# Hybrid decoder layer on eight cores: four raw weight buffers in the second stage, its levels 14 steps apart, its query transfers later, and the attention gate's two units computed there

## The chip, the cores and the metric

One Trainium2 chip, eight NeuronCores, one launch. Each core runs the same program on its own rotated copy of the input. The time is device microseconds of the slowest core. Engines: TensorE (PE, with its weight loads as PEld), VectorE (DVE), ScalarE (ACT), GpSimd (POOL) and SyncE (SP), which here only issues transfers.

## The reference, cut to what matters

Sequence 2048, model width 1024, float32, depth 1. Three causal mixers run on the same modulated, normalised input h.

```python
h = standardize(x) * (1 + scale) + shift
proj = h @ w_in                       # 9216 columns: 36 blocks of 256
# A: stick-breaking attention, 8 heads x 64
beta = sigmoid(q_a . k_a / 8); a[t,s] = beta[t,s] * prod_{s<j<t} (1 - beta[t,j]); o_a = a @ v_a
y_a = o_a * silu(z_a)
# B: HGRN2, 4 heads x 128
f = lb + (1 - lb) * sigmoid(f_b); S_t = diag(f_t) S_{t-1} + (1 - f_t) i_t^T; o_b = S_t^T silu(q_b)
y_b = rmsnorm(o_b) * w * silu(z_b)
# C: gated causal convolution, 3 taps
y_c = post_c * conv(pre_c * u_c, w) * silu(z_c)
merged = sigmoid(g_a) * (y_a @ W_a) + sigmoid(g_b) * (y_b @ W_b) + sigmoid(g_c) * (y_c @ W_c)
out = standardize(alpha * x + (1 + gate) * (merged @ w_out)) * ln_g + ln_b
```

`z_a`, the attention's gate, is what the change moves.

## The kernel before, in words

Each core owns 256 of the 2048 positions. All weights lie in memory as units of 1 MB: 128 partitions x 2048 floats, which stand for 1024 rows by 256 columns (`U_QA` to `U_OUT`, L48 to L52). Float32 products are made in three passes: each operand is split into a high and a low part, and `three_passes` (L79) multiplies high by high, high by low and low by high. So each unit goes through the same chain, in two pieces of 512 KB: SP loads the piece into a raw buffer, ACT copies it rounded into `w_hi` (`split_high`, L67), then DVE (piece 0) or POOL (piece 1) subtracts into `w_lo` (`split_low`, L73). `w_hi` and `w_lo` have two buffers each, one per unit; `raw` has two buffers, one per piece, so a piece may be loaded only when the low part of the unit before it is done.

Three stages follow each other, each with its own semaphores and a barrier between them.

1. `prefix` computes h, the keys, values, forget gates and inputs of all positions. It is not touched. It leaves the raw weights of units 0 and 1 of the next stage.
2. `mixers` (L759) computes 14 units for the core's own positions (`B_UNITS`, L92), 16 steps each; a step is one block of 128 rows by 128 columns in three passes, and TensorE runs all 224 steps in order. Unit i's bank is `acc[i % 2]`. Between the steps, at places written out by hand (`H_DIAG` to `H_MEAN`, L754 to L756), the recurrence B is woven in: products of the diagonal at step 40, then seven levels 12 steps apart, 16 products each, that double the covered distance, then the turned ends (136), the chunk's state (142), the outputs (152) and the mean squares (160). Between two levels DVE makes two operands (`k_left`, `q_right`), POOL joins `suf`, DVE joins `f` and takes the level's scores, POOL adds them. DVE, ACT and POOL walk the same step numbers: at step 1 of a unit they take the unit before it and split the unit after it. ACT's order holds the sigmoids, the copies of the query units, the square of the outputs at `H_OUT` + 4, and the transfers of the queries into the attention's layout (`move_queries`, eight of 128 KB for each query unit, issued on ACT's queue at step 8 of the unit after it). Stage two also loads head 0's keys and values, from SP between the weights. The last thing is y_c: after unit 13 (`U_POST + 1`) DVE multiplies, ACT copies the high part and DVE makes the low part, and only then the stage ends.
3. `attention_and_output` (L1268) computes attention in 64 slots (8 heads x 4 key blocks x 2 query blocks): scores on TensorE, two sigmoids on ACT, a scan on DVE, a product on POOL, a turn on TensorE, high and low parts on ACT and DVE, and the product with the values. TensorE fills each slot with steps of units of its own (`C_UNITS`, L93): the two of z_a, gates, branches, output. `steps_until` (L1252) sets how many: 8 before the first slot (`BEFORE`), up to step 232 (`WOVEN`) by the last, up to branch A's first step in eight more slots (`TAIL`), then eight a slot. `loaded` (L1336) counts which load a split waits for. At the start SP loads unit 1 (unit 0 is there), and ACT's queue begins with the two splits of unit 1, ahead of the first sigmoids.

```python
B_UNITS = [U_QB, U_QB + 1, U_ZB, U_ZB + 1, U_PRE, U_U, U_ZC, U_POST, U_QA, U_QA + 1, U_PRE + 1, U_U + 1, U_ZC + 1, U_POST + 1]
H_DIAG = 2 * STEPS + 8
H_LEVEL = [H_DIAG + 12 * (n + 1) for n in range(NL)]
H_TURN, H_STATE, H_OUT, H_MEAN = (H_LEVEL[-1] + n for n in (12, 18, 28, 36))
WOVEN = 232
```

Of the kernel before, what the change touches and what calls it, by code (L numbers as in the profile page):

```python
# [91 lines left out]
B_UNITS = [U_QB, U_QB + 1, U_ZB, U_ZB + 1, U_PRE, U_U, U_ZC, U_POST, U_QA, U_QA + 1, U_PRE + 1, U_U + 1, U_ZC + 1, U_POST + 1]  # L92
C_UNITS = ([U_ZA, U_ZA + 1] + [U_GATE + 4 + i for i in range(4)] + [U_BRANCH + 2, U_BRANCH + 3]  # L93
# [661 lines left out]
H_LEVEL = [H_DIAG + 12 * (n + 1) for n in range(NL)]  # L755
H_TURN, H_STATE, H_OUT, H_MEAN = (H_LEVEL[-1] + n for n in (12, 18, 28, 36))  # L756


def mixers(nc, sem, g, w, par, w_all, scr):  # L759

    with ExitStack() as ctx:
# [18 lines left out]
        ones, eps, tables = sb("ones", [P, P]), sb("eps", [P, 1]), sb("tables", [P, 1])  # L780
        taps, norm_w = sb("taps", [P, TAPS, WB]), sb("norm_w", [P, 1])
# [4 lines left out]
        ho_hi, ho_lo, y_bc = g["ho_hi"], g["ho_lo"], g["y_bc"]  # L786

        par_loaded, hg_loaded = s_("par_loaded"), s_("hg_loaded")
        w_loaded, w_hi_done, w_lo_done = [s_(f"w_loaded{i}") for i in range(2)], s_("w_hi_done"), [s_(f"w_lo_done{i}") for i in range(2)]
# [20 lines left out]
        SIGMOIDS = [U_QB, U_QB + 1, U_ZB, U_ZB + 1, U_ZC, U_ZC + 1]  # L810
        position = B_UNITS.index

        @block.sync
        def _(sp):
            def load_piece(j):
                after(sp, w_lo_done[j % 2], j // 2 - 1)
                cols = slice((j % 2) * PIECE, (j % 2 + 1) * PIECE)
                unit = (B_UNITS + C_UNITS[:1])[j // 2]
                sp.dma_start(w["raw"][j % 2][:], w_all[unit, :, cols]).then_inc(w_loaded[j % 2], 16)
# [7 lines left out]
            for j in range(6, 2 * len(B_UNITS) + 2):  # L827
# [8 lines left out]
            sp.wait_ge(kv_loaded, 64)  # L836

# [82 lines left out]
        def _(act):  # L920
            def split(i):
                for piece in range(2):
                    j = 2 * i + piece
                    after(act, w_loaded[j % 2], 16 * (j // 2 - 1))
                    after(act, unit_done, i - 1)
                    split_high(nc, w, piece, i, piece).then_inc(w_hi_done, 1)
# [28 lines left out]
            for n in range(B_STEPS + STEPS):  # L955
# [29 lines left out]
            act.wait_ge(unit_taken, position(U_POST + 1) + 1)  # L985
            high_y(1, yc, slice(2, WB))
# [3 lines left out]
        def _(dve):  # L990
# [17 lines left out]
            def take(i):  # L1008
# [7 lines left out]
                elif unit in (U_ZB, U_ZB + 1):  # L1016
                    silu(i, zb[:, two, :])
                elif unit in (U_QA, U_QA + 1):
# [6 lines left out]
                elif unit in (U_U, U_U + 1):  # L1025
# [6 lines left out]
                    convolve(n)  # L1032
# [48 lines left out]
            def split(i):  # L1081
                dve.wait_ge(w_hi_done, 2 * (i - 1) + 1)
                split_low(w, 0, i, 0, nc.vector).then_inc(w_lo_done[0], 1)
# [3 lines left out]
            for n in range(B_STEPS + STEPS):  # L1087
# [40 lines left out]


            dve.wait_ge(y_hi_done, 3)  # L1130
            nc.vector.tensor_tensor(y_bc[:, 3, 2:WB, :], yc[:, 2:WB, :], y_bc[:, 2, 2:WB, :].bitcast(F32), ALU.subtract).then_inc(y_end_done, 1)
# [110 lines left out]
WOVEN = 232  # L1242
# [624 lines left out]
```

## Time and profile before

| | |
|---|---|
| three runs | 843.01, 846.42, 846.88 us; median 846.42 |
| profiled execution | 849.45 us; span of its slowest core, core 3, 847.7 us |
| spans of the other cores | 830.3 to 841.6 us |
| mean granted clock | 0.965 (core 3) to 0.976 |
| TensorE busy, core 3 | 760.7 us (90%) |
| DVE, ACT, POOL busy | 438.3, 319.8, 277.8 us |
| memory | 111.53 MB moved, mean 132 GB/s |
| `w_hi` copy of a piece, ACT | 1.06 us, 86 times |
| `w_lo` of a piece, POOL; DVE | 2.4 us, 38 times; 1.2 us where nothing holds it |
| sigmoid of a unit, ACT; product or copy of a unit's bank, DVE | 0.60 us; 0.69 us |
| stage two, core 3 | first product at 460.1, first product of stage three at 587.8 us |

Times are microseconds from the core's first instruction unless marked ns. A row of the timeline has its start, its duration, the engine, the line, the operation, output<-inputs and, in brackets, how long the engine idled before it and what ended that idling. ACTq and SPq are the engines' instruction queues issuing transfers. The granted clock is a share of full speed (2.4 GHz); 0.5 is 1.2 GHz.

### The profile page before, as it was taken

The page shows a single profiled execution, that of the slowest core. Times are in us where ns is not written, and L with a number is a line of the kernel's source. Part 1 is how long each engine was busy: PE and PEld are TensorE (multiplying, and loading weights), DVE is VectorE, ACT ScalarE, POOL GpSimd, SP SyncE. Part 2 cuts the span into 40 slices and gives each one's busy share as a digit, 9 for nine tenths or more (in the row PEclk, how much of TensorE's full clock was granted, in tenths as well). Part 3 has the DMA queues.
Part 4 walks back from the last instruction along what each step waited for, and adds up shares of the span by engine and source line. Part 5 has one row for each costly group of instructions (what it writes and reads, how often), then busy time and mean ns, then how long its engine had stood idle before and what let it go on. Part 6 is the DMA issues. An engine that isn't in the chain of part 4 may idle for free. (4 is left out here: it accounts for less than half of the span.)

```text
span 847.7 us, 13558 instructions; the slowest of 8 cores (830.3 to 847.7 us)
## 1 busy us (share of the span) xinstructions
PE 760.7 (90%) x5472; PEld 716.1 (84%) x5472; DVE 438.3 (52%) x623; ACT 319.8 (38%) x513; POOL 277.8 (33%) x272
## 2 busy tenths in 40 slices
PE   1579699999999999999999989886999999999785
PEld 1457588999999889988998989876899999999784
DVE  4786555233324330033200488465787888785476
ACT  3315226322112131211311322242777778775331
POOL 0342013110002120112202675423566776785111
PEclk9979799999999999999999989998999999999998
DMA  8773742774422020010202436683876578723661
GB/s 234 248 236 77 198 174 77 200 245 148 164 88 88 1 63 1 2 63 0 63 1 69 132 103 170 166 198 85 200 198 175 143 191 216 197 75 119 182 222 50
DMA packets 52846, 111.53 MB, mean 132 GB/s; under 512 B 4912, under 2 KB 26416, under 8 KB 51760
## 3 DMA queue, kind: packets, MB, share of 16 engines
q1 hardware_dynamic: 38960, 90.74, 37.6%
q10 hardware_dynamic: 13824, 19.93, 7.5%
q8 instruction: 43, 0.70, 0.4%
q14 instruction: 19, 0.16, 0.1%
HBM read 89.68 MB, written 18.87 MB: 128 GB/s over the span
## 5 line engine op out<-in xcount | busy, mean ns | idle before, releaser
L76 POOL TENSOR_TENSOR w_lo<-w_raw,w_hi 128x1024 fp32r<-128x1024 f32 x38 | 93.0, 2449 | 239.5 <-ACT w_hi L70 239.4
L70 ACT ACTIVATE w_hi<-w_raw 128x1024 fp32r<-128x1024 f32 x86 | 90.0, 1058 | 104.1 <-DMA w_raw<-in_w_all 75.7
L84 PE MATMUL a_acc<-w_hi,a_hp_hi 128*128 128x256 f32 x448 | 128.9, 288 | 0.0
L84 PE MATMUL a_acc<-w_hi,a_hp_lo 128*128 128x256 f32 x448 | 126.7, 283 | 0.0
L84 PE MATMUL a_acc<-w_lo,a_hp_hi 128*128 128x256 f32 x448 | 126.6, 283 | 0.0
L84 PE MATMUL a_acc<-a_hp_hi,w_hi 128*128 128x512 f32 (+1 forms) x256 | 101.2, 395 | 5.7 <-POOL a_hp_lo L705 5.7
L84 PE MATMUL a_acc<-a_hp_lo,w_hi 128*128 128x512 f32 (+1 forms) x256 | 96.9, 378 | 0.0
L84 PE MATMUL a_acc<-a_hp_hi,w_lo 128*128 128x512 f32 (+1 forms) x256 | 96.6, 377 | 0.0
L76 DVE TENSOR_TENSOR w_lo<-w_raw,w_hi 128x1024 fp32r<-128x1024 f32 x48 | 69.5, 1451 | 39.6 <-ACT w_hi L70 39.5
L1763 POOL TENSOR_TENSOR c_hit<-c_hit,c_left 128x512 f32<-128x512 f32 (+1 forms) x64 | 74.2, 1161 | 45.6 <-DVE c_left L1628 43.7
L84 PEld LDWEIGHTS a_acc<-w_hi,a_hp_hi 128*128 128x128 f32 x448 | 84.8, 189 | 0.2 <-DVE a_ev L594 0.2
L84 PEld LDWEIGHTS a_acc<-w_hi,a_hp_lo 128*128 128x128 f32 x448 | 84.7, 189 | 0.0
L84 PEld LDWEIGHTS a_acc<-w_lo,a_hp_hi 128*128 128x128 f32 x448 | 84.7, 189 | 0.0
L1628 DVE TENSOR_TENSOR_SCAN c_left<-c_z,c_left,c_hit 128x512 f32<-128x512 f32 x48 | 61.5, 1280 | 21.1 <-ACT c_z L1534 19.0
L84 PE MATMUL c_acc<-ho_hi,w_hi 128*128 128x256 f32 x224 | 64.9, 290 | 7.2 <-PEq L1813 6.1
L84 PE MATMUL b_acc<-ho_hi,w_hi 128*128 128x256 f32 (+1 forms) x224 | 66.6, 297 | 4.5 <-POOL w_lo L76 2.7
L84 PE MATMUL c_acc<-ho_lo,w_hi 128*128 128x256 f32 x224 | 64.6, 288 | 0.0
L84 PE MATMUL c_acc<-ho_hi,w_lo 128*128 128x256 f32 x224 | 64.5, 288 | 0.0
L84 PE MATMUL b_acc<-ho_hi,w_lo 128*128 128x256 f32 (+1 forms) x224 | 64.5, 288 | 0.0
L84 PE MATMUL b_acc<-ho_lo,w_hi 128*128 128x256 f32 (+1 forms) x224 | 64.4, 288 | 0.0
L84 PEld LDWEIGHTS a_acc<-a_hp_hi,w_hi 128*128 128x128 f32 x256 | 50.2, 196 | 14.2 <-issue 5.5
L84 PEld LDWEIGHTS a_acc<-a_hp_hi,w_lo 128*128 128x128 f32 x256 | 50.1, 196 | 9.3
(240 smaller groups left out, 1817.9 us busy)
## 6 DMA issues: line engine op xcount, KB each, us to landing
w_raw<-in_w_all SPq DMA_DIRECT2D x86, 512.0 KB, 4.9
a_arena<-in_x SPq DMA_DIRECT2D x16, 512.0 KB, 7.9
values<-a_ev ACTq DMA_DIRECT2D x32, 256.0 KB, 2.4
keys<-a_ev ACTq DMA_DIRECT2D x24, 256.0 KB, 3.4
a_ev<-in_w_mod SPq DMA_DIRECT2D x11, 512.0 KB, 5.7
a_arena<-in_w_mod SPq DMA_DIRECT2D x8, 512.0 KB, 4.5
k_hl<-keys SPq DMA_DIRECT2D x8, 512.0 KB, 8.9
c_k_hl<-keys SPq DMA_DIRECT2D x8, 512.0 KB, 8.5
```

The lines of the kernel that those rows point to most:

```text
L70: return nc.scalar.activation(w["hi"][unit % 2][:, cols], w["raw"][place][:], ACT.Copy)
L76: return engine.tensor_tensor(w["lo"][unit % 2][:, cols], w["raw"][place][:], w["hi"][unit % 2][:, cols].bitcast(F32), ALU.subtract)
L84: mm = nc.tensor.matmul(out, a, b, start=start and n == 0, stop=stop and n == 2)
L1628: nc.vector.tensor_tensor_scan(to[:, 0:width][:, ::-1], miss[:, 0:width][:, ::-1], hit[u % HITS][:, 0:width][:, ::-1], start, ALU.mult, AL ...
L1763: nc.gpsimd.tensor_tensor(hit[u % HITS][:, 0:width], hit[u % HITS][:, 0:width], to[:, 1:width + 1], ALU.mult).then_inc(a_done, 1)
```

## The change

It has four parts. Stage two gets a second pair of raw buffers (`even_raw`): even units use it, odd units the old pair, so a piece waits for the low part of two units back, and stage two now loads units 0 and 1 of stage three. The levels are 14 steps apart, and the mean squares come 10 steps after the outputs, not 8. The query transfers of the first query unit are issued two steps after the kT copy (`H_TURN + 6`), those of the second two steps after the square (`H_OUT + 6`). The convolutions move from the end of unit `U_U`'s take to step 9 of the unit after. The two units of z_a become stage two's last, with the sigmoid and the product as for other gates; `za` moves to a tile that both stages see; y_c's high and low parts come inside the first of them. Stage three loses these 32 steps; `WOVEN` is 216. With this the special places are steps 54 to 138 for the levels, 150, 156, 166 and 176; stage two has 256 steps.

```diff
-B_UNITS = [..., U_ZC + 1, U_POST + 1]
-C_UNITS = ([U_ZA, U_ZA + 1] + [U_GATE + 4 + i for i in range(4)] + [U_BRANCH + 2, U_BRANCH + 3]
+B_UNITS = [..., U_ZC + 1, U_POST + 1,
+           U_ZA, U_ZA + 1]
+C_UNITS = ([U_GATE + 4 + i for i in range(4)] + [U_BRANCH + 2, U_BRANCH + 3]
...
-H_LEVEL = [H_DIAG + 12 * (n + 1) for n in range(NL)]
-H_TURN, H_STATE, H_OUT, H_MEAN = (H_LEVEL[-1] + n for n in (12, 18, 28, 36))
+H_LEVEL = [H_DIAG + 14 * (n + 1) for n in range(NL)]
+H_TURN, H_STATE, H_OUT, H_MEAN = (H_LEVEL[-1] + n for n in (12, 18, 28, 38))
...
+        even_raw = dict(w, raw=[sb(f"raw{i}", [P, PIECE]) for i in range(2)])
...
+        def raw_of(i):
+            return w if i % 2 else even_raw
...
             def load_piece(j):
-                after(sp, w_lo_done[j % 2], j // 2 - 1)
-                cols = slice((j % 2) * PIECE, (j % 2 + 1) * PIECE)
-                unit = (B_UNITS + C_UNITS[:1])[j // 2]
-                sp.dma_start(w["raw"][j % 2][:], w_all[unit, :, cols]).then_inc(w_loaded[j % 2], 16)
+                i, piece = divmod(j, 2)
+                after(sp, w_lo_done[piece], i - 2)
+                cols = slice(piece * PIECE, (piece + 1) * PIECE)
+                unit = (B_UNITS + C_UNITS[:2])[i]
+                sp.dma_start(raw_of(i)["raw"][piece][:], w_all[unit, :, cols]).then_inc(w_loaded[j % 4], 16)
...
             sp.wait_ge(kv_loaded, 64)
+            for piece in range(2):
+                sp.wait_ge(w_loaded[2 + piece], 16 * (len(B_UNITS) // 2))
...
-                if r == 8 and i - 1 in (position(U_QA), position(U_QA + 1)):
-                    move_queries(B_UNITS[i - 1] - U_QA)
...
+                if n in (H_TURN + 6, H_OUT + 6):
+                    move_queries((H_TURN + 6, H_OUT + 6).index(n))
...
-            act.wait_ge(unit_taken, position(U_POST + 1) + 1)
-            high_y(1, yc, slice(2, WB))
+                if n == STEPS * (position(U_POST + 1) + 1) + 4:
+                    act.wait_ge(unit_taken, position(U_POST + 1) + 1)
+                    high_y(1, yc, slice(2, WB))
...
+                elif unit in (U_ZA, U_ZA + 1):
+                    silu(i, za[:, two, :])
...
-                    convolve(n)
...
+                if r == 9 and i and B_UNITS[(i - 1) % len(B_UNITS)] in (U_U, U_U + 1):
+                    convolve(B_UNITS[i - 1] - U_U)
...
-            dve.wait_ge(y_hi_done, 3)
-            nc.vector.tensor_tensor(y_bc[:, 3, 2:WB, :], yc[:, 2:WB, :], ...
+                if n == STEPS * (position(U_POST + 1) + 1) + 8:
+                    dve.wait_ge(y_hi_done, 3)
+                    nc.vector.tensor_tensor(y_bc[:, 3, 2:WB, :], yc[:, 2:WB, :], ...
...
-WOVEN = 232
+WOVEN = 216
...
-            same = [u for u in range(1, i + 1) if (u in PREFETCHED) == (i in PREFETCHED)]
+            same = [u for u in range(2, i + 1) if (u in PREFETCHED) == (i in PREFETCHED)]
...
-            for j in range(2, 6):
-                load_piece(*divmod(j, 2))
+            for piece in range(2):
+                load_piece(2, piece)
...
             def split(i, piece):
-                act.wait_ge(*loaded(i, piece))
+                after(act, *loaded(i, piece))
...
-                if kind == "z":
-                    act.wait_ge(bank_done, n + 1)
-                    nc.scalar.activation(za[:, 2 * (arg - U_ZA):2 * (arg - U_ZA) + 2, :], acc[n % 2][:], ACT.Sigmoid).then_inc(z_sig, 1)
...
-                if kind == "z":
-                    dve.wait_ge(z_sig, BANK_OF["z"].index(n) + 1)
-                    cols = slice(2 * (arg - U_ZA), 2 * (arg - U_ZA) + 2)
-                    nc.vector.tensor_tensor(za[:, cols, :], bank[:], za[:, cols, :], ALU.mult).then_inc(by_dve, 1)
```

## Rows read from the trace of the kernel before

**Rows 1.** Spans of the cores: from first to last instruction, mean granted TensorE clock.
```profile
core 3: 847.7 us, clock 0.965
```
**Rows 2.** Busy time by stretch, core 3: us, engines (instructions), PEclk, DMA share, GB/s.
```profile
604.00:780.00 176.00, 173.91 (x1354) 167.22 (x1354) 139.42 (x152) 131.55 (x234) 124.66 (x128) 1.00 0.65 168
...
460.00:468.00 8.00, 7.86 (x53) 7.89 (x54) 1.23 (x1) 2.35 (x3) 6.42 (x7) 0.79 0.78 252
...
492.00:508.00 16.00, 12.00 (x79) 11.82 (x77) 14.90 (x14) 3.07 (x3) 10.07 (x7) 0.79 0.26 85
548.00:556.00 8.00, 4.27 (x11) 2.23 (x11) 3.11 (x3) 2.57 (x3) 1.11 (x1) 0.79 1.01 240
...
588.00:604.00 16.00, 14.01 (x77) 13.43 (x78) 6.86 (x11) 6.93 (x12) 6.25 (x8) 0.73 0.56 138
```
**Rows 3.** Waits from 455 to 604 us, core 3: us in total, times, longest.
```profile
PE c_acc L84 <- PEq L1813: 6.1, 1, 6.1
...
PE b_s L868 <- DVE b_k_left L1060: 5.5, 2, 4.0
...
PE b_s L901 <- ACT b_sq L971: 3.7, 1, 3.7
...
PE b_acc L84 <- POOL w_lo L76: 2.7, 2, 1.4
...
PE c_z L1427 <- DVE c_left L1628: 2.0, 1, 2.0
```
**Rows 4.** ACT's timeline, and how the weights' transfers of stage two landed.
```profile
486.34 1.06 ACT L70 ACTIVATE w_hi<-w_raw 128x1024 fp32r<-128x1024 f32 x1 [3.97 <-DMA w_raw<-in_w_all]
...
DMA to landing us min/median/max: 3.3/4.6/8.0
```
**Rows 5.** The chain that ended last: start, us, what.
```profile
772.92 2.50 PE c_acc L84 x21
```
**Rows 6.** Timelines of ACT and TensorE around the first query transfers.
```profile
545.61 1.33 ACTq L948 DMA_DIRECT2D q_hl<-b_q_parts  x2
...
550.87 1.02 ACT L971 ACTIVATE b_sq<-b_m 128x1024 f32<-128x1024 f32 x1 [4.21 <-issue]
...
541.64 0.38 PE L893 MATMUL b_m<-b_scores,b_v 128*128 128x128 f32 x2
...
545.13 0.36 PE L84 MATMUL b_acc<-ho_hi,w_hi 128*128 128x256 f32 x1
```
**Rows 7.** Timelines of POOL and DVE where both work on SBUF.
```profile
494.53 2.64 POOL L76 TENSOR_TENSOR w_lo<-w_raw,w_hi 128x1024 fp32r<-128x1024 f32 x1 [1.84 <-ACT w_hi L70]
...
494.90 2.82 DVE L1060 TENSOR_TENSOR b_k_left<-b_k,b_suf 128x512 f32<-128x512 f32 x1
...
501.34 0.69 DVE L1060 TENSOR_TENSOR b_k_left<-b_k,b_suf 128x512 f32<-128x512 f32 x1
...
584.20 2.42 DVE L1131 TENSOR_TENSOR y_bc<-b_yc,y_bc 128x512 fp32r<-128x512 f32 x1 [1.73 <-ACT y_bc L952]
```
**Rows 8.** Timelines of TensorE, POOL and DVE: a level's products and its joins.
```profile
482.06 1.89 PE L868 MATMUL b_s<-b_q_right,b_k_left 128*128 128x64 f32 x16
...
489.90 1.52 POOL L1152 TENSOR_TENSOR b_suf<-b_suf,b_f 128x512 f32<-128x512 f32 x1
...
499.49 1.76 DVE L1071 TENSOR_TENSOR b_f<-b_f 128x512 f32<-128x512 f32 x1 [0.56 <-POOL b_suf L1152]
```
**Rows 9.** TensorE's timeline: scores of attention slots 0 and 63.
```profile
593.06 0.49 PE L1427 MATMUL c_z<-k_hl,q_hl 128*128 128x384 f32 x1
...
766.54 0.39 PE L1427 MATMUL c_z<-c_k_hl,q_hl 128*128 128x512 f32 x1
```
**Rows 10.** Waits from 745 to 820 us, core 3.
```profile
PE c_acc L84 <- DVE w_lo L76: 4.6, 2, 3.4
```
**Rows 11.** Busy time by stretch: core 3, then core 6.
```profile
460.00:588.00 128.00, 109.25 (x849) 105.92 (x850) 80.80 (x90) 41.36 (x45) 68.51 (x59) 0.94 0.53 149
...
460.00:588.00 128.00, 107.32 (x813) 103.64 (x813) 80.28 (x92) 39.76 (x44) 63.34 (x53) 0.91 0.51 140
```

More of the change, by code:

```diff
@@ L785, in mixers @@
         ident, mask, state = (g[n] for n in ("ident", "mask", "state"))
-        ho_hi, ho_lo, y_bc = g["ho_hi"], g["ho_lo"], g["y_bc"]
+        ho_hi, ho_lo, y_bc, za = g["ho_hi"], g["ho_lo"], g["y_bc"], g["za"]
         par_loaded, hg_loaded = s_("par_loaded"), s_("hg_loaded")
-        w_loaded, w_hi_done, w_lo_done = [s_(f"w_loaded{i}") for i in range(2)], s_("w_hi_done"), [s_(f"w_lo_done{i}") for i in range(2)]
+        w_loaded, w_hi_done, w_lo_done = [s_(f"w_loaded{i}") for i in range(4)], s_("w_hi_done"), [s_(f"w_lo_done{i}") for i in range(2)]
         unit_done, sig_done, q_hi_done, unit_taken = s_("unit_done"), s_("sig_done"), s_("q_hi_done"), s_("unit_taken")
@@ L809, in mixers @@
         CONV_STEPS = 2 * TAPS + 1
-        SIGMOIDS = [U_QB, U_QB + 1, U_ZB, U_ZB + 1, U_ZC, U_ZC + 1]
+        SIGMOIDS = [U_QB, U_QB + 1, U_ZB, U_ZB + 1, U_ZC, U_ZC + 1, U_ZA, U_ZA + 1]
         position = B_UNITS.index
+        def raw_of(i):
+            return w if i % 2 else even_raw
         @block.sync
@@ L826, in _ @@
             load_piece(5)
-            for j in range(6, 2 * len(B_UNITS) + 2):
+            for j in range(6, 2 * len(B_UNITS) + 4):
                 load_piece(j)
@@ L923, in split @@
                     j = 2 * i + piece
-                    after(act, w_loaded[j % 2], 16 * (j // 2 - 1))
+                    after(act, w_loaded[j % 4], 16 * (i // 2))
                     after(act, unit_done, i - 1)
-                    split_high(nc, w, piece, i, piece).then_inc(w_hi_done, 1)
+                    split_high(nc, raw_of(i), piece, i, piece).then_inc(w_hi_done, 1)
             def sigmoid(i):
@@ L1082, in split @@
                 dve.wait_ge(w_hi_done, 2 * (i - 1) + 1)
-                split_low(w, 0, i, 0, nc.vector).then_inc(w_lo_done[0], 1)
+                split_low(raw_of(i), 0, i, 0, nc.vector).then_inc(w_lo_done[0], 1)
             split(1)
@@ L1127, in _ @@
                     nc.vector.tensor_tensor(yb[:], yb[:], k[:], ALU.mult).then_inc(yb_done, 1)
-            dve.wait_ge(y_hi_done, 3)
-            nc.vector.tensor_tensor(y_bc[:, 3, 2:WB, :], yc[:, 2:WB, :], y_bc[:, 2, 2:WB, :].bitcast(F32), ALU.subtract).then_inc(y_end_done, 1)
+                if n == STEPS * (position(U_POST + 1) + 1) + 8:
+                    dve.wait_ge(y_hi_done, 3)
+                    nc.vector.tensor_tensor(y_bc[:, 3, 2:WB, :], yc[:, 2:WB, :], y_bc[:, 2, 2:WB, :].bitcast(F32), ALU.subtract
+                                            ).then_inc(y_end_done, 1)
             dve.wait_ge(y_end_done, 1)
@@ L1137, in split @@
                 pool.wait_ge(w_hi_done, 2 * (i - 1) + 2)
-                split_low(w, 1, i, 1, nc.gpsimd).then_inc(w_lo_done[1], 1)
+                split_low(raw_of(i), 1, i, 1, nc.gpsimd).then_inc(w_lo_done[1], 1)
             def low_y(n, tile, cols):
@@ L1234 @@
     else:
-        BANKS.append((i, "z" if unit < U_QB else "gate" if unit < U_BRANCH else "out", unit, KD))
+        BANKS.append((i, "gate" if unit < U_BRANCH else "out", unit, KD))
 C_STEP = [(n, r) for n, bank in enumerate(BANKS) for r in range(2 * bank[3])]
 NSTEPS = len(C_STEP)
-BANK_OF = {kind: [n for n in range(len(BANKS)) if BANKS[n][1] == kind] for kind in ("z", "gate", "branch", "out")}
+BANK_OF = {kind: [n for n in range(len(BANKS)) if BANKS[n][1] == kind] for kind in ("gate", "branch", "out")}
 UNIT_START = [min(s for s in range(NSTEPS) if BANKS[C_STEP[s][0]][0] == i) for i in range(len(C_UNITS))]
@@ L1285, in attention_and_output @@
         o_hl = sb("o_hl", [P, OWN])
-        za, ya = sb("za", [P, WB, OWN]), [sb(f"ya{i}", [P, OWN]) for i in range(2)]
+        za, ya = g["za"], [sb(f"ya{i}", [P, OWN]) for i in range(2)]
         ya_hi, ya_lo = sb("ya_hi", [P, WB, OWN], F32R), sb("ya_lo", [P, WB, OWN], F32R)
@@ L1826, in build @@
         g.update(q_hl=sb("q_hl", [P, HEADS, OWN], F32R), q_lh=sb("q_lh", [P, HEADS, OWN], F32R),
-                 y_bc=sb("y_bc", [P, 4, WB, OWN], F32R),
+                 y_bc=sb("y_bc", [P, 4, WB, OWN], F32R), za=sb("za", [P, WB, OWN]),
                  k_hl=sb("k_hl0", [P, T], F32R), v_hl=sb("v_hl0", [P, NT, P], F32R))
```

9 lines of the change are left out of this document (4 added, 5 removed).

## The prediction

> **What bounds the kernel now.** I read four views in turn: the spans of the cores, the granted clock by stretch, TensorE's waits in the second stage, and what the engine named in each wait had itself waited for. Core 3 ends last, at 847.7 us; the profiled execution took 849.45 us, 1.75 us more [rows 1]. That is 3.0 us above the median of the runs shown, 846.42. About 0.5% (4.2 us) is what a measurement of this kernel can tell from no change.
>
> In the third stage TensorE is the bound: from 604 to 780 us it is busy for 173.9 of 176 us at a granted clock of 1.00 [rows 2]. In the second stage and at its end it is not. It idles there 4.0 + 1.5 us for a level's left operand, 3.7 us for the square, 2.7 us in two waits for POOL's low part of the weights, and 6.1 us at the stage's end; at the third stage's start comes another 2.0 us for the scan [rows 3]. After the long waits the granted clock drops from 2.4 to 1.2 GHz for a while: 0.79 of full speed over 492 to 508 us and over 548 to 556 us, and 0.73 over the first 16 us of the third stage [rows 2]. So a stall is paid for about one and a half times.
>
> Three causes stand behind these waits.
> - *Weights arrive late.* ACT's high copy waits 3.97 us for a transfer just ahead of the 4.0 us level stall [rows 4]; POOL's low part and then POOL's and DVE's level work stand behind it in order. Before the change, piece 1 of unit i+1 may be loaded only once POOL's low part of unit i is done. Take T, where TensorE starts unit i-1. A unit is 16 steps of 3 matmuls, 0.119 us each (2.50 us for 21 [rows 5]), so 0.357 us a step and 5.7 us a unit. The low part ends at about T + 4.6 (two ACT copies of 1.06, then POOL's 2.4, as in the table ahead). TensorE needs the next one at step 4 of unit i+1, T + 11.4 + 1.4; 3.5 us of copying go off. That leaves 4.8 us for a transfer whose landing takes 3.3 to 8.0, median 4.6 us [rows 4]. It is a coin toss for each unit that has nothing else woven in.
> - *ACT's queue.* Eight query transfers, from 545.61 on, end where the square starts, at 550.87 [rows 6]: 5.3 us, while the mean-square product is already due.
> - *The stage's end.* The last product of yc, its high copy, then DVE's low part, stretched to 2.42 us while POOL runs its own, and only then the barrier [rows 7].
>
> **The change, part by part,** against core 3.
>
> 1. *Two units move from stage three to stage two.* 32 steps by 0.357 = 11.4 us more there and 11.4 less in stage three, whose TensorE is full [rows 2]. Net 0. Their sigmoid on ACT (0.60) and product on DVE (0.69, both in the table) move along, beside products.
> 2. *Four raw buffers.* Now the load of unit i+2 may start when unit i is split, so the 4.8 us become 4.8 + 5.7 = 10.5 us, more than the 8.0 us maximum [rows 4]. The two waits on POOL (2.7 us) go, and with them the lateness ahead of the levels. If the cover is gone (landing over 10.5 us), each such unit costs the excess. The second stage now also waits at its end for unit 17's load: it starts about 4.6 us into unit 14 and two units follow, so it has 6.8 us plus the closing chain (below, 1.5); cost 0, with the maximum landing at most 1.
> 3. *Levels 14 steps apart.* A level's chain [rows 8] is DVE's two operands (0.69 each), POOL's join (1.5), DVE's join (1.75): about 4.6 us, plus 1.9 us of take and split (0.7 and 1.2, table) where a unit ends. The room grows from 12 to 14 steps, 4.3 to 5.0 us, plus 1.9 us of level products. So 6.2 us of room become 6.9 against a need of 6.5. The two stalls (5.5 us) shrink to an estimated 1.5.
> 4. *Query transfers after the square.* The first eight go out at step 156. ACT is then busy 5.3 us; behind them wait the copy of the second query unit (0.6), both splits of unit 11 (2.1) and the square (1.0). TensorE has until step 176 20 steps (7.1 us) and the output products, 541.64 to 545.13 = 3.5 us [rows 6]: 10.6 us. ACT is through the splits at 8.0, POOL's low part comes at 10.4 and is needed four steps later, at 12. The square ends near 9.5. So no stall, with 1 to 1.5 us to spare. The second eight follow the square; behind them stand unit 12's split and the root, neither due for 8 us or more. The 3.7 us wait goes. SP's queue is passed by none of this.
> 5. *Convolutions at step 9 of a unit* and yc's last parts inside the new units: same instructions, behind products. Cost 0; if DVE is late here, the next level's operands are late by as much.
>
> Idle in stage two: 4.0 + 1.5 + 3.7 + 2.7 = 11.9 us become an estimated 2.4 (1.5 for levels, 0.9 for the rest): **-9.5**. The bounds are 0 and 11.9.
> Clock in stage two: (1 - 0.79) x 16 = 3.4 and 0.21 x 8 = 1.7 us, less 0.4 lost while idle: **-4.7**. The one at the stage's start (0.79 over 8 us) stays.
> Stage's end: sigmoid 0.60, product 0.69, some 0.4 of hand-overs and the 1.15 us from DVE's last end (586.62) to the next stage: 2.9 in place of 6.1: **-3.2**.
> Start of stage three: unit 1's raw weights are there, so ACT no longer waits ten microseconds in front of the first sigmoid. Idle 2.0 goes. The clock cost 0.27 x 16 = 4.3 us. What a border with a shorter chain costs can be read at the start of stage two: 0.79 over 8 us = 1.7 us [rows 2]. So 6.3 become 1.7: **-4.6**, and between 0 and -6.3.
> Weave: 64 attention slots span 593.06 to 766.54, 2.75 us each [rows 9]. With 3.25 steps a slot for 3.5 they would take 2.66, 5.7 us less in all. Some slots are already held by DVE's low part; I put **+1.0** back (bounds 0 and 5.7).
> Tail: TensorE waits 4.6 us for low parts of late units [rows 10]. There the weave is over and loads follow each other with two buffers. The stretch of plain steps shrinks from 56 to 40, one unit in three and a half, and the first of the two late loads starts under woven slots: 4.6 become an estimated 1.6: **-3.0**, its bounds 0 and -4.6.
>
> Sum: -9.5 - 4.7 - 3.2 - 4.6 + 1.0 - 3.0 = **-24.0**; 849.45 - 24.0 = 825.4 us. Against the median the gain is 21.0: core 3's bad start of stage three is partly its own, and the other late cores lack part of it. I forecast **825.4**. With all bounds favourable (2.4 + 1.7 + 1.0 + 1.6 more) it is 818.7; with half of each term kept (12 us), 837. Its own range is 818 to 833.
>
> **A rule that speaks against it.** DVE's left operand took 2.82 us beside POOL's low part, against 0.69 elsewhere [rows 7]. With weights on time, each split comes at the start of a unit, always just ahead of some level's operands.
> The Trainium skill, "SBUF — State Buffer", section "SBUF: two separate sides", says that DVE with two SBUF inputs and GpSimd take a shared pair of ports as an exclusive lock for a whole instruction. By that rule, which the two rows bear out, the lock now falls on every unit boundary among the levels.
>
> **Rivals.**
> - *A: the lock takes the place of the late weights.* Five unit boundaries lie among the levels. At each 2.1 us (2.82 - 0.69) come on top of a need of 6.5 us against 6.9. Where half of it hides behind the next level: 5 x 1.05 = 5.3 us, less the 1.5 counted, and one clock drop (1.7): +5.5, 831 us. For it: rows 7. Against: most levels do not meet a boundary. Chance 0.14.
> - *B: stage three's filler is missed.* If the slots stay at 2.75 us, because DVE, ACT and POOL set them, the woven 5.7 us are not saved, and the shorter tail shows some 2 us of the last head's chain: +6.7, 832 us. For it: slots that wait for DVE. Against: TensorE idle only 2.1 of 176 us [rows 2]. Chance 0.11.
> - *C, slower: the memory's rate is the ceiling.* Stage two moves 149 GB/s x 128 us = 19.1 MB on core 3 [rows 11], and four more pieces make 21.2. My stage two has 120 us: 177 GB/s. If all cores together get no more than core 6 does now, 140 GB/s, it takes 151 us: +31, 856 us. It decides below 147 GB/s (slower by over 0.5%). For it: the DMA share is 1.01 over 548 to 556. Against: that stretch moved 240 GB/s [rows 2]. Chance 0.04.
> The Trainium skill, "DMA: Bandwidth & Descriptors", section "Issuing engines are not separate DMA queues", says that transfers issued from different engines interleave on the same 16 DMA engines; the 1.01 share while ACT and SP both issued agrees. By it moving the queries relieves ACT alone.
> - *D: prefetching doesn't do what it says*, as SP takes pieces strictly in order and the keys and values sit between them: the waits on POOL stay, and so does the level stall that late weights made: 2.7 + 4.0 - 0.9 and 1.7 of clock: +7.5, 833 us. Chance 0.06.
>
> **How the numbers follow.** The forecast has 0.65. A, B and D give 831 to 833 each; two together 840, still faster by over 0.5% (842.2). The range is 817 to 839. Chance of faster 0.91, within 0.5% 0.04 (three rivals at once, or small gains), slower 0.05 (C and a little unforeseen).
>
> **What would show it.** Right: no wait of mean_squares() for the square; no unit that waits for POOL; stage two about 120 us from its first product to stage three's; 3 us at its end; the first sigmoid of attention within 5 us of stage three's start; slots of 2.67 us. Wrong: level waits of over 4 us in sum (A), slots still at 2.75 (B), landings over 10 us (C), ACT still waiting for the DMA in most units (D). A saving under 10 us would mean that I took idle time for bound time.

## The result, and the profile after

The changed kernel takes 835.27 us (median of five runs, 829.93 to 877.60), the kernel before 846.42 in the same session: ratio 0.9873, 95% interval [0.9837, 0.9909]. The gain is 11 us, about half of the 21 that were forecast; the time lies inside the range. (In the run of 877.60 one die ran at a granted clock of 0.85 to 0.88; it is left out of the ratio.)

The profiled execution took 829.93 us, 19.5 less than the profiled one of before. That flatters the change: the core 3 on which the forecast was made had a third stage of 259.9 us where its seven neighbours had 250.6 to 254.8. So the stages are compared here by medians over the eight cores of a profiled execution. "Stage two" runs from the first product into a `b_` accumulator to the first into a `c_` one, "stage three" from there to the end; the start of stage two, which the change doesn't touch, lies anywhere from 448 to 475 us, from core to core and run to run, and so is left out of the sum. "Clock" is the stage's length times (1 - mean granted clock).

| medians, us | stage two | of it: TensorE idle | clock | border | stage three | of it: idle | clock | two + three |
|---|---|---|---|---|---|---|---|---|
| before | 127.4 | 12.4 | 7.3 | 5.5 | 254.3 | 8.0 | 7.4 | 381.7 |
| after | 132.9 | 10.1 | 7.7 | 2.4 | 236.8 | 4.6 | 4.3 | 369.7 |
| forecast, core 3 | 121.7 | 2.4 | about 2.7 | 2.9 | 241.9 | | | 363.6 |
| after, core 3 | 132.3 | 10.7 | 5.3 | 2.4 | 237.3 | 4.9 | 4.3 | 369.6 |

("Border": the wait in front of stage three's first product; it counts in stage two's length, but not in "idle". The forecast row is core 3 of before, 127.7 and 259.9, plus the prediction's terms.) On core 3 stage three gave 4.6 us more than forecast and stage two is 10.6 us longer than forecast. By the medians stage three gave 17.5 us of the forecast 18.0, and stage two grew by 5.5 us where it should have shrunk by 6.0.

The stretches of core 3 after, for [rows 2] (us, busy us and instructions of PE, PEld, DVE, ACT, POOL, granted clock, DMA share, GB/s):

```profile
604.00:780.00 176.00, 174.02 (x1347) 166.54 (x1346) 141.34 (x152) 131.17 (x235) 122.45 (x127) 1.00 0.64 166
524.00:532.00 8.00, 7.63 (x52) 7.66 (x53) 7.65 (x8) 0.63 (x1) 7.09 (x4) 0.79 0.69 198
548.00:556.00 8.00, 8.00 (x58) 7.04 (x58) 3.12 (x3) 3.49 (x4) 1.43 (x1) 1.00 0.89 227
572.00:580.00 8.00, 5.87 (x27) 5.90 (x28) 6.50 (x7) 3.47 (x4) 3.72 (x2) 0.59 0.42 131
588.00:596.00 8.00, 5.57 (x35) 5.39 (x34) 2.80 (x8) 2.71 (x4) 3.20 (x4) 0.79 0.15 17
596.00:604.00 8.00, 8.00 (x62) 7.66 (x62) 5.36 (x6) 6.10 (x12) 3.51 (x6) 1.00 0.96 236
```

At 548 to 556, where the wait for the square was, TensorE is now busy throughout at 1.00. At the border one stretch of 8 us is at 0.79 and the next is back at 1.00, as forecast. But two new drops have come, at 524 and, deeper, at 572.

The waits of core 3 after, from 455 to 604 us (us in total, times, longest), for [rows 3] and [rows 4]:

```profile
ACT w_hi L70 <- issue: 5.0, 1, 5.0
...
PE b_acc L84 <- DVE w_lo L76: 7.7, 3, 4.1
...
ACT w_hi L70 <- DMA b_raw<-in_w_all: 2.5, 2, 1.4
...
PE c_acc L84 <- PEq L1819: 2.4, 1, 2.4
...
PE b_acc L84 <- POOL w_lo L76: 2.0, 2, 1.3
...
PE b_s L878 <- issue: 1.0, 3, 0.4
```

Gone are the wait for the square, the two for a level's operand (1.0 is left of 5.5), and nearly all of ACT's waiting for weights. In their place TensorE waits 7.7 us for **DVE's** low part, a wait that this stretch did not have. The timelines of DVE, POOL, ACT and TensorE (start, us, what) tell why, at three places, the first of them a wait for POOL. It is at step 52 (unit 3's second piece):

```profile
472.24 1.06 ACT L70 ACTIVATE w_hi<-w_raw 128x1024 fp32r<-128x1024 f32 x1 [0.20 <-DMA w_raw<-in_w_all]
...
472.18 0.67 POOL L1186 MEMSET b_mask<- 128x64 f32 x7
...
478.99 2.37 POOL L76 TENSOR_TENSOR w_lo<-w_raw,w_hi 128x1024 fp32r<-128x1024 f32 x1
```

The weights are on time: the high copy ends at 473.30. POOL is still building the levels' masks, from 472.18 to 478.99, and TensorE waits 1.35 us for the low part. The second place, step 128, the start of unit 8:

```profile
518.56 1.75 DVE L1083 TENSOR_TENSOR b_f<-b_f 128x512 f32<-128x512 f32 x1 [0.37 <-POOL b_suf L1166]
520.23 0.68 DVE L1005 TENSOR_TENSOR b_pre<-b_acc,b_sig 128x512 f32<-128x512 f32 x1
520.94 2.15 DVE L1049 TENSOR_TENSOR b_conv<-b_conv,b_pre 128x512 f32<-128x512 f32 x1
523.02 1.21 DVE L76 TENSOR_TENSOR w_lo<-b_raw,w_hi 128x1024 fp32r<-128x1024 f32 x1
...
519.72 2.82 POOL L76 TENSOR_TENSOR w_lo<-b_raw,w_hi 128x1024 fp32r<-128x1024 f32 x1
...
524.37 0.36 PE L84 MATMUL b_acc<-ho_hi,w_hi 128*128 128x256 f32 x1 [2.74 <-DVE w_lo L76]
```

ACT's high copies of this unit were ready before 517. DVE first does a level's join, the take of unit 6 and its product with the convolution, which lies beside POOL's low part and takes 2.15 us. This wait is 2.7 to 2.8 us on all eight cores. The third, step 224, the start of unit 14:

```profile
546.45 1.03 ACT L981 ACTIVATE b_sq<-b_m 128x1024 f32<-128x1024 f32 x1 [2.18 <-PE b_m L904]
546.45 1.24 ACTq L958 DMA_DIRECT2D q_hl<-b_q_parts  x2
...
550.37 2.01 ACTq L958 DMA_DIRECT2D q_lh<-b_q_parts  x2
552.48 2.01 ACT L70 ACTIVATE w_hi<-b_raw 128x1024 fp32r<-128x1024 f32 x2 [5.00 <-issue]
554.51 1.28 ACT L985 ACT_TABLE_LOAD   x1
555.80 1.12 ACT L985 ACTIVATE b_suf<-b_s,b_eps 128x1024 f32<-128x1024 f32 x1
...
549.85 1.88 PE L911 MATMUL b_s<-b_sq,b_ones 128*128 128x512 f32 x4
...
514.58 1.80 DVE L1016 SCALAR_TENSOR_TENSOR b_conv<-b_prod,b_taps,b_conv 128x256 f32<-128x256 f32 x4
...
556.96 3.37 DVE L1137 RECIPROCAL b_k<-b_suf 128x256 f32<-128x256 f32 x2 [0.96 <-ACT b_suf L985]
...
566.09 3.82 DVE L1016 SCALAR_TENSOR_TENSOR b_conv<-b_prod,b_taps,b_conv 128x256 f32<-128x256 f32 x4
569.83 1.75 DVE L1137 RECIPROCAL b_k<-b_suf 128x256 f32<-128x256 f32 x1
...
572.76 1.22 DVE L76 TENSOR_TENSOR w_lo<-b_raw,w_hi 128x1024 fp32r<-128x1024 f32 x1
...
565.80 2.52 POOL L76 TENSOR_TENSOR w_lo<-b_raw,w_hi 128x1024 fp32r<-128x1024 f32 x1 [2.99 <-ACT w_hi L70]
...
574.13 0.55 PE L84 MATMUL b_acc<-ho_hi,w_hi 128*128 128x256 f32 x1 [4.08 <-DVE w_lo L76]
```

ACT begins to issue the eight query transfers as the square starts and is through with them at 552.38; from the square's end at 547.48 it idles for 5.00 us. Only then come the high copy of unit 12, a load of the root's function table (1.28 us) and, at 555.80, the root. The root lets DVE begin four reciprocals of 1.7 us, and these, the convolution's four taps (3.82 us beside POOL's low part at 565.80; the other column block's four took 1.80 at 514.58) and the take and product of unit 12 stand in DVE's queue ahead of unit 14's low part. TensorE stands 4.08 us, and the clock is at 0.59 over 572 to 580.

In stage three the 64 slots start closer together. TensorE's timeline, scores of slots 1 and 63, for [rows 9]:

```profile
596.77 0.40 PE L1441 MATMUL c_z<-k_hl,q_hl 128*128 128x512 f32 x1
...
759.28 0.40 PE L1441 MATMUL c_z<-c_k_hl,q_hl 128*128 128x512 f32 x1
```

With slot 0 at 595.23 the slots take (759.28 - 595.23) / 63 = 2.60 us, for 2.75 before. Core 3's 2.75 held 1.9 us of clock loss in its first slots; the medians over the cores are 2.71 and 2.60.

### The profile page after: what moved, and what is told of

It is laid out like the page before. It is cut to its first block and busy times, and to the rows that moved or that the text cites. A ratio compares the mean times of both kernels' runs of the same rounds, so it can differ in the third digit from the quotient of the medians.

```text
span 828.2 us, 13561 instructions; the slowest of 8 cores (818.9 to 828.2 us)
## 1 busy us (share of the span) xinstructions
PE 752.8 (91%) x5472; PEld 708.8 (86%) x5472; DVE 447.4 (54%) x623; ACT 318.4 (38%) x513; POOL 284.7 (34%) x272
## 5 line engine op out<-in xcount | busy, mean ns | idle before, releaser
L76 POOL TENSOR_TENSOR w_lo<-w_raw,w_hi 128x1024 fp32r<-128x1024 f32 x30 | 75.2, 2507 | 192.0 <-ACT w_hi L70 191.9
L70 ACT ACTIVATE w_hi<-w_raw 128x1024 fp32r<-128x1024 f32 x70 | 72.2, 1054 | 37.8 <-DMA w_raw<-in_w_all 18.7
L84 PE MATMUL b_acc<-ho_hi,w_hi 128*128 128x256 f32 (+1 forms) x256 | 76.2, 298 | 11.6 <-DVE w_lo L76 7.7
L76 DVE TENSOR_TENSOR w_lo<-w_raw,w_hi 128x1024 fp32r<-128x1024 f32 x40 | 64.8, 1621 | 20.2 <-ACT w_hi L70 19.9
L84 PE MATMUL b_acc<-ho_hi,w_lo 128*128 128x256 f32 (+1 forms) x256 | 74.1, 290 | 0.0
L84 PE MATMUL b_acc<-ho_lo,w_hi 128*128 128x256 f32 (+1 forms) x256 | 74.0, 289 | 0.0
L84 PEld LDWEIGHTS b_acc<-ho_hi,w_hi 128*128 128x128 f32 x256 | 50.5, 197 | 13.0 <-issue 10.5
L84 PE MATMUL c_acc<-ho_hi,w_hi 128*128 128x256 f32 x192 | 55.0, 287 | 2.4 <-PEq L1819 2.4
L84 PEld LDWEIGHTS a_acc<-a_hp_lo,w_hi 128*128 128x128 f32 x256 | 50.0, 195 | 7.3
```

The lines of the kernel that those rows point to most:

```text
L70: return nc.scalar.activation(w["hi"][unit % 2][:, cols], w["raw"][place][:], ACT.Copy)
L76: return engine.tensor_tensor(w["lo"][unit % 2][:, cols], w["raw"][place][:], w["hi"][unit % 2][:, cols].bitcast(F32), ALU.subtract)
L84: mm = nc.tensor.matmul(out, a, b, start=start and n == 0, stop=stop and n == 2)
```

## The experiments

Each is an edit of the changed kernel. The ratios are to the kernel before on the same chip, whose median was 846.64 us beside the first four, 850.53 beside the next four and 850.54 beside the last three. The sums of the two stages repeat more closely (369.7 and 369.4 us for the same kernel), so small effects are read from them. Each variant was profiled once, and the two stages of the same kernel taken alone differed by 1.3 and 1.0 us between its two profiles; so differences of under 2 us in a sum are not shown.

**The change again**, with no edit.

> The changed kernel itself, beside the variants on one chip. The first comparison gave 0.987 of the kernel before; the profiles gave 19.5 us (849.45 to 829.93) where the medians gave 11. Theory (the two profiled executions lie at opposite ends of their kernels' spread): the ratio comes again at 0.985 to 0.990, and this profile shows the same waits in the second stage, about 132 us from its first product to the third stage's. Rival (the profile pair is the truth and the median was pulled up): 0.978 to 0.982.

Ratio 0.9853 [0.9802, 0.9905]; stage two 131.6, stage three 237.8, sum 369.4 us. The theory held. The waits stand at the same steps; on two of the cores the one at 224 was 1.9 and 2.2 us and the one at 208 was 2.1 and 1.8.

**DVE's last third thinned out**: the reciprocals 16 steps apart, with the last product and the parts of y_b 24 steps later.

```diff
-                if H_MEAN + 6 <= n < H_MEAN + 6 + 8 * HG and (n - H_MEAN - 6) % 8 == 0:
+                if H_MEAN + 6 <= n < H_MEAN + 6 + 16 * HG and (n - H_MEAN - 6) % 16 == 0:
...
-                if n == H_MEAN + 36:
+                if n == H_MEAN + 60:
```

> The four reciprocals 16 steps apart in place of 8, y_b's last product and parts behind them; all other work the same. Theory (DVE is the second stage's bound in units 12 to 14, as the reciprocals, the convolution and late splits stand in one queue): the wait for DVE's low part at unit 14 (4.1 us) and at unit 13 (0.9) go to under 1 us in sum, the granted clock there stays near 1.00 in place of 0.59 (3.3 us), the second stage is 7 to 8 us shorter, the ratio 0.977 to 0.981. Rival (the weights or ACT's queue, busy with the query transfers, make the low part late, and DVE only happens to be last): the waits stay above 3 us and the ratio within 0.3% of the changed kernel's.

The wait at step 224 is 0 to 1.1 us instead of 4.1, and stage two's clock loss 2.7 instead of 6.8. Waits of its slowest core from 455 to 604 us:

```profile
PE c_acc L84 <- PEq L1819: 4.1, 1, 4.1
PE b_acc L84 <- DVE w_lo L76: 3.9, 2, 2.8
```

The border grew from 2.4 to 4.1, because y_b's parts now come close to the end; so stage two gained 4.7 and not 6.4, and the sum is 365.7, 3.7 below the change. The ratio, 0.9855 [0.9802, 0.9909], is that of the change, as the rival had it, and not the 0.977 to 0.981 of the theory; in its profiled execution the slowest core began stage two only at 474.7 us. The waits decide for the theory: the 4.1 us come through DVE's queue. 16 steps is too far.

**The second eight query transfers later**, behind the root instead of ahead of it.

```diff
-                if n in (H_TURN + 6, H_OUT + 6):
+                if n in (H_TURN + 6, H_MEAN + 6):
```

> The second eight query transfers after the root (step 182) in place of ahead of it (step 172). Theory (their 5 us on ACT's queue hold the root, and so the reciprocals and all behind them on DVE): the root starts about 2.5 us sooner after the mean squares, the wait at unit 14 falls from 4.1 to 1 to 2.5 us, the ratio 0.982 to 0.985. Rival (DVE has simply too much to do between the root and unit 14, wherever the root stands): wait at unit 14 within 1 us of 4.1 and ratio as the changed kernel's.

Ratio 0.9773 [0.9728, 0.9818], sum 364.7: 4.7 us below the change. ACT's timeline now has the copy of unit 12 held by TensorE and not by the issues:

```profile
560.11 2.01 ACT L70 ACTIVATE w_hi<-b_raw 128x1024 fp32r<-128x1024 f32 x2 [2.63 <-PE b_acc L84]
...
561.77 0.60 ACTq L958 DMA_DIRECT2D q_hl<-b_q_parts  x1
...
563.43 1.12 ACT L985 ACTIVATE b_suf<-b_s,b_eps 128x1024 f32<-128x1024 f32 x1
```

The transfers are issued from 561.77 to 567.15 while the root, which stands ahead of them, runs in their midst. It comes 7.0 us behind the square's start (556.45), for 9.4 in the change, DVE's reciprocals begin earlier, the wait at 224 falls to 1.1 us and the one at 208 goes. The theory held, with a larger gain than it gave. TensorE would have held the copy of unit 12 for 2.63 us in any case, so the issues delayed the root by some 2.4 us, and that cost the change 4.7 us through two further queues.

**Two raw buffers again**, all else as changed.

```diff
-            return w if i % 2 else even_raw
+            return w
...
-                after(sp, w_lo_done[piece], i - 2)
+                after(sp, w_lo_done[piece], i - 1)
```

> The changed kernel with the old two raw buffers: a piece waits again for the low part of the unit before it; unit 1 of the third stage is still loaded in the second, and so at its very end. Theory (the second pair pays, mostly at the stage's border and against late weights): ACT waits for DMA again in most units (over 20 us in sum, against 2.7), TensorE waits at least 3 us more in the second stage, its end takes 6 to 8 us in place of 2.4, the ratio 0.995 to 1.003. Rival (DVE's queue hides the late weights, so the second pair pays only at the border): waits inside the second stage within 1 us of the changed kernel's, ratio 0.990 to 0.994.

Ratio 1.0033 [1.0006, 1.0061], sum 383.0: with all else in place the buffers are worth 13.6 us, more than the 12.0 of the whole change. The theory held. Waits of its slowest core from 455 to 604 us:

```profile
ACT w_hi L70 <- DMA w_raw<-in_w_all: 64.3, 23, 13.5
...
PE b_acc L84 <- DVE w_lo L76: 6.2, 5, 2.5
PE b_acc L84 <- POOL w_lo L76: 5.2, 6, 2.0
PE b_s L877 <- DVE b_k_left L1071: 2.8, 2, 1.6
PE b_m L891 <- ACT b_kT L975: 2.0, 1, 2.0
```

Late weights come back as many small waits, and in the border (7.5 us for 2.4, in medians), where stage two now also waits for unit 1 of stage three, which the kernel before did not load there.

**The gate's units back in stage three**, `WOVEN` 232.

```diff
-           U_ZA, U_ZA + 1]
-C_UNITS = ([U_GATE + 4 + i for i in range(4)] + [U_BRANCH + 2, U_BRANCH + 3]
+C_UNITS = ([U_ZA, U_ZA + 1] + [U_GATE + 4 + i for i in range(4)] + [U_BRANCH + 2, U_BRANCH + 3]
```

> The changed kernel with the two units of z_a back in the third stage (and 232 woven steps). The first stage's length scatters by 20 us between cores and runs, so I also read the median over the cores of the second stage (first product to the third stage's) and of the third: 132 and 237 us in the changed kernel, 127.4 and 254.3 before. Theory (moving them is neutral in products and pays only at the border, where y_c's last parts no longer stand behind TensorE's last product): second stage 11.4 shorter and 3 us of border longer, third 11 to 12 longer; sum 372 to 374 against 369.5; ratio 0.992 to 0.997. Rival (the third stage is bound by the attention's chain on DVE, ACT and POOL, and took the two units for free): sum 361 or less, ratio under 0.98.

Ratio 0.9883 [0.9819, 0.9947], sum 375.2: the move is worth 5.8 us, more than the 2.5 to 4.5 of the theory, and the rival fell. The chain of y_b and y_c that the two units had covered stands bare at the border:

```profile
PE c_acc L84 <- PEq L1826: 10.5, 1, 10.5
```

In medians that is 10.4 for 2.4, and for 5.5 in the kernel before, whose mean squares came 16 steps earlier. Step 224 is here the border itself, so the wait of 4.1 us that stood there is part of the 10.4. Stage two is 9.7 us shorter than with the two units, stage three 15.5 longer.

**Levels 12 steps apart**, the places behind them unmoved.

```diff
-H_LEVEL = [H_DIAG + 14 * (n + 1) for n in range(NL)]
-H_TURN, H_STATE, H_OUT, H_MEAN = (H_LEVEL[-1] + n for n in (12, 18, 28, 38))
+H_LEVEL = [H_DIAG + 12 * (n + 1) for n in range(NL)]
+H_TURN, H_STATE, H_OUT, H_MEAN = (H_LEVEL[-1] + n for n in (26, 32, 42, 52))
```

> The changed kernel with the levels 12 steps apart again; turn, state, outputs and mean squares stay at their steps. Theory (the level stalls of the kernel before came from weights that arrived late, which the second raw pair has cured; the spacing is then too wide by itself): waits for the left operand under 2 us in sum, the 1.3 us wait for POOL at step 52 gone, the 2.7 us wait at step 128 smaller as DVE meets the last level earlier; sum of the two stages 367 to 370. Rival (DVE's and POOL's chain needs 6.5 us a level): 4 to 6 us of waits for the left operand and a clock drop, sum 373 or more.

My theory, that weights on time would do without the spacing, fell, and the rival held. Ratio 0.9868 [0.9816, 0.9921]. Waits of its slowest core:

```profile
PE b_s L878 <- DVE b_k_left L1072: 6.5, 2, 4.3
PE b_acc L84 <- DVE w_lo L76: 5.4, 2, 4.2
```

Two levels wait, 2.2 and 4.3 us, and the sum is 374.4, 5.0 above the change, 4.2 of it clock. What the closer levels took away is as telling: the waits at steps 52 (POOL) and 128 are gone on all cores. A level's products at step 52, and the level's own wait at step 124, delayed TensorE just there, and covered the lateness.

**The convolution back in its unit's take.**

```diff
+                    convolve(n)
...
-                if r == 9 and i and B_UNITS[(i - 1) % len(B_UNITS)] in (U_U, U_U + 1):
-                    convolve(B_UNITS[i - 1] - U_U)
```

> The changed kernel with the convolutions back at the end of the take of the u units, ahead of that unit's split. Theory (DVE has the same work in one queue, so only the place of the wait moves): the wait at unit 13 grows from 0.9 to 3 to 5 us, that at unit 14 shrinks by about as much, sum of the stages within 2 us of 369.5. Rival (step 9 matters by itself, for the low part of the next unit no longer stands behind 2.4 to 4.4 us of convolution): second stage 3 us longer or more, sum 372.5 or more.

Ratio 0.9807 [0.9750, 0.9864], sum 367.8, 1.6 below the change, as the theory had it. The waits at 128 and 224 go; a level and unit 13 wait instead:

```profile
PE b_acc L84 <- DVE w_lo L76: 3.5, 1, 3.5
PE b_s L878 <- DVE b_k_left L1073: 2.8, 1, 2.8
```

The lateness moved along DVE's queue. Item 5 of the change brings nothing that these runs can show.

**Both cures**: the late transfers, and reciprocals 12 steps apart with y_b 10 steps later.

```diff
-                if n in (H_TURN + 6, H_OUT + 6):
+                if n in (H_TURN + 6, H_MEAN + 6):
...
-                if H_MEAN + 6 <= n < H_MEAN + 6 + 8 * HG and (n - H_MEAN - 6) % 8 == 0:
+                if H_MEAN + 6 <= n < H_MEAN + 6 + 12 * HG and (n - H_MEAN - 6) % 12 == 0:
```

> Both cures at once: second eight query transfers after the root, reciprocals 12 steps apart, y_b's product and parts ten steps later. Alone they left 1.1 us of waits at unit 14 each, and the 16-step spread lengthened the border from 2.4 to 4.1 us. Theory (one queue, DVE, and both take from it what stands ahead of the low parts): no wait of over 0.5 us after step 128, border 2.4, second stage 123.5 to 125 us, sum 361 to 364, ratio 0.970 to 0.977. Rival (they cure the same microseconds, as either alone already did): sum as with the later transfers alone, 364 to 366.

Ratio 0.9761 [0.9703, 0.9819], sum 363.5. The border stays at 2.4, but 1.1 us is left at step 224, where the theory allowed 0.5. The sum is 1.2 below the late transfers alone, too little to tell theory from rival: once the root is on time the thinning adds little or nothing.

**Levels four steps later** as well, reciprocals 10 apart.

```diff
-H_DIAG = 2 * STEPS + 8
+H_DIAG = 2 * STEPS + 12
...
```

> Both cures, and the whole recurrence four steps later (the first product of it at step 44), so that DVE's take and split of a unit come ahead of a level's group and not behind it at steps 98 and 112. (Reciprocals 10 steps apart, to leave room.) Theory (the 2.7 us wait at step 128 is one of order: unit 8's low part stands behind a level's operands, scores and join, although its high part had been ready for 6 us): that wait goes to under 0.7 us, second stage 122.5 to 124 us, sum 360 to 362. Rival (DVE is full among the levels, so the same time is lost at the next level's left operand): waits for the left operand of 2 us or more appear and the sum stays at 363 to 365.

The rival held, and the loss was larger than it said: ratio 0.9818 [0.9764, 0.9872], sum 368.3, 4.8 worse than both cures without the shift (whose reciprocals were 12 apart). Waits of its slowest core:

```profile
PE b_s L878 <- DVE b_k_left L1072: 3.9, 1, 3.9
PE b_m L903 <- DVE b_state L1126: 3.5, 1, 3.5
```

The low part is no longer what step 128 waits for; a level, which now stands at that same step, and the outputs wait in its place. This shift found no free place among the levels on DVE to which the lateness could be put.

**The product of unit 6 out of POOL's way**: both cures, and the product with the convolution moved from the take (ahead of the low part) to step 9 of the next unit (behind it).

```diff
-                    nc.vector.tensor_tensor(conv[:], conv[:], pre[:, :, 0:OWN], ALU.mult).then_inc(conv_step, 1)
...
+                if r == 9 and i and B_UNITS[(i - 1) % len(B_UNITS)] in (U_ZC, U_ZC + 1):
+                    m = B_UNITS[i - 1] - U_ZC
+                    nc.vector.tensor_tensor(conv[:], conv[:], pre[:, :, 0:OWN], ALU.mult).then_inc(conv_step, 1)
```

> Both cures, levels where the change has them, and the convolution's product with its gate moved from the take to step 9 of the next unit, so that it no longer stands ahead of the low part. In the changed kernel it took 2.15 us beside POOL's low part, 0.69 elsewhere. Theory (DVE and POOL cannot both work on SBUF operands, so what stands there is stretched): DVE's low part takes its place and its stretch, 2.3 us or more in place of 1.2, and the wait at step 128 falls only by 0.4 to 1.0 us from 2.7. Rival (the product itself is slow, as it reads what was just written): the wait falls by 2.0 us or more.

The timeline of POOL and DVE on its slowest core, core 4:

```profile
520.24 2.82 POOL L76 TENSOR_TENSOR w_lo<-b_raw,w_hi 128x1024 fp32r<-128x1024 f32 x1
...
521.35 2.79 DVE L76 TENSOR_TENSOR w_lo<-b_raw,w_hi 128x1024 fp32r<-128x1024 f32 x1
524.07 0.68 DVE L1108 TENSOR_TENSOR b_conv<-b_conv,b_pre 128x512 f32<-128x512 f32 x1
```

The instruction that DVE puts beside POOL's low part is the one that is stretched: now the low part takes 2.79 us, and the product 0.68. The wait at 128 falls only from 2.7 to 2.1 or 2.2, by about the product's own 0.68 us. The theory held: the stretch of 1.5 us was not taken away, only passed on. What that wait lost, and half a microsecond at step 224, came back in part at step 240 (1.07 us for 0.47). The sum, 363.8, is that of both cures; the ratio 0.9754 [0.9707, 0.9801].

The Trainium skill, "SBUF — State Buffer", section "SBUF: two separate sides", says that of a DVE instruction with two SBUF inputs and a GpSimd instruction that reads SBUF, the one that starts first holds the shared ports for its whole length and the other waits. The two timelines agree with it on DVE's side: 2.15 and 2.79 us where the same instructions take 0.68 and 1.21 alone, and both end only after POOL's has ended, by 0.55 and 1.08 us. Why POOL's own, which started first, took 2.82 us and not 2.4 they do not show.

**Shift and product together**, reciprocals 10 apart.

```diff
-H_DIAG = 2 * STEPS + 8
+H_DIAG = 2 * STEPS + 12
...
```

> The shift by four steps and the moved product together. Theory: with the order mended, the product's place is worth little: sum within 1 us of the shift alone (360 to 362), no wait over 0.7 us at step 128. Rival (both were needed): the sum is 2 us or more below each of the two alone.

Ratio 0.9796 [0.9743, 0.9849], sum 368.1, as with the shift alone: a level waits 3.2 us, the outputs 2.9 (median). The sum lies within 1 us of the shift alone, as the theory had it, but both are some 7 us above the 360 to 362 that it gave.

## Why the prediction was half right

It had the side and the range, and 10 of its 21 us did not come. By the stages' medians 12.0 of the 24.0 us of the sum are missing, 11.5 of them in stage two.

**Right.** *The late weights* (item 2): ACT waits 2.7 us for the DMA instead of 50.2, and the buffers are worth 13.6 us by experiment, more than the item counted. *Levels* (item 3): 1.0 us where 1.5 was estimated; at 12 steps they wait 6.5. *The square* (first half of item 4): no wait. *Border*: 2.4 for 2.9. *Moved units* (item 1): their 11.4 us only change place, and what they cover, above all the border, is worth 5.8 us by experiment. *Stage three*: the slots shrank by 0.11 us in the medians for the forecast 0.09, so the +1.0 for slots held by DVE was not needed (core 3's 2.75 held 1.9 us of the clock loss that the sum has under the start of the stage); the tail's wait for low parts went from 4.6 [rows 10] to 0.8, -3.8 for -3.0; the first sigmoid starts 4.9 us behind stage three's first product. On core 3 stage three is 22.6 us shorter; -18.0 was forecast (-11.4 - 4.6 + 1.0 - 3.0). In medians it is 17.5: what core 3 gave beyond the forecast comes from its own long stage three of before, and is luck.

**Failed: item 4's sentence on the second eight transfers**, "behind them stand unit 12's split and the root, neither due for 8 us or more". The root was due at once: its mean squares ended at 551.73, and it came at 555.80, behind the issues (to 552.38), unit 12's high copies (2.01) and a table load (1.28) that the prediction did not list. I priced what stands behind the issues by TensorE's need of the split, and did not follow the root to its next reader. Four reciprocals and a convolution that falls among them sit in DVE's one queue ahead of unit 14's low part. Measured: 4.1 us at step 224 and 0.9 at step 208, and a clock of 0.59 over 8 us. Moving the eight issues alone gives back 4.7 us. Thinning the reciprocals, or taking the convolution out from among them, shortens or ends the wait at 224 too (the latter only moves it to other steps), so no single instruction of that queue is the cause.

**Failed: items 3 and 5 where they meet at step 128**, "cost 0; if DVE is late here, the next level's operands are late by as much". DVE was late, but what waited was the next unit's low part (2.7 us, and 0.79 over 8 us: 1.7). That is rival A's mechanism, in part: the lock lengthens the product by 1.5 and the taps by 2.0 us. It was looked for in the levels' operands. Moving the product away removes 0.6 us, its own length, and passes the lock on to the low part. So I estimate that of the 2.7 us the lock makes 1.5 (2.15 - 0.68), the product's place 0.7, and the rest of DVE's order, a join and a take ahead of the low part, 0.6. No run took the lock itself away, or gave DVE less work there; the split is not shown.

**Failed in part: item 2's "the two waits on POOL go".** Those two, near the end, did. Two others came at steps 36 and 52, 0.6 and 1.35 us. At 36 it is still the weights: ACT's copy of that piece had waited 1.44 us for the DMA. At 52 it is no matter of weights but of POOL's masks. Before, level 0 came ahead of TensorE's need and covered it; with levels at 12 steps that wait is gone again.

So the term "idle in stage two" was mis-sized: on core 3 it went from 12.4 (of which the prediction counted 11.9) to 10.7, 1.7 us and not 9.5, which is 7.8 of the 10.6 us. With it went the clock, where -4.7 was forecast and -2.1 came (2.6); the border gave 0.5 back. Of those 2.1, 1.7 are the drop at the stage's start, which was said to stay and which core 3 happened not to have this time. In medians the clock's loss did not shrink at all, 7.3 to 7.7.

Rival B fell with the slots, D with ACT's waits. C too: stage two moved its added pieces at up to 326 GB/s in a stretch, and the odd units' pieces land in 3.5, 5.5 and 9.3 us (least, median, most) for 3.3, 4.6 and 8.0 [rows 4], still within the 10.5 of room.

The best versions, both cures (0.9761) and those with the product moved (0.9754), lie about 1% below the change, by ratios taken on other chips, and 6 us by the sums. What is left in them is some 6 us idle in stage two, 2 to 3 of it at step 128.

## What to carry to other kernels

When a stall is removed, the engine that was hidden behind it is due at once: go through each in-order queue once more at the new, earlier times, and follow every late instruction to its next reader and that reader's queue, not just to TensorE. Transfers issued by a computing engine are instructions of its queue; put them behind the work that someone waits for. Where two engines hold each other up, moving one instruction away may only choose which is stretched, as it did here.

## What the runs showed of the hardware

- *Issues on ACT.* Eight transfers of 128 KB took 5.93 us to issue in the change and 5.38 behind the root, about 0.7 each. They left ACT idle for 5.00 us ahead of an activation that needed none of them. Activations ahead of them (the square, the root) ran beside the issues.
- *Price of a stall in clock.* The wait of 2.74 us ended at 524.37, and 524 to 532 ran at 0.79: 1.6 us more for 2.7. The one of 4.08 ended at 574.13, and 572 to 580 ran at 0.59: 0.41 x 5.9 = 2.4 more for 4.1. Both cost some 60% on top on core 3; its waits of 0.6 to 1.35 us (at steps 36, 52, 208) left their stretches at 1.00 and cost themselves alone. The length of a wait does not settle its price: with both cures, core 1 had the same 2.73 us at step 128 and core 5 2.74, and both stayed at 1.00; the border's 2.43 us was followed by 0.79 on core 3 and by 1.00 on core 1.
- *DVE beside POOL.* Stretched were the product 0.68 to 2.15, the low part 1.21 to 2.79 and four taps 1.80 to 3.82 us; in each case POOL's own low part took 2.5 to 2.8 us instead of 2.4. At 560.91 a DVE instruction on 128x4 elements took 1.93 us and ended at 562.84, as POOL's low part did (562.80).
- *Stage one scatters.* The untouched first stage ended anywhere from 448 to 475 us. That is more than any effect studied here, and ratios of a few runs hardly tell versions 1% apart without the stages' own lengths.
